# A transformer layer on eight cores: each 1 MB unit of weights loaded by two 512 KB transfers with 4 KB rows

## The edit

Each whole unit lies in DRAM as two blocks, one for each half of its columns, of 128 rows x 4 KB without gaps. SyncE issues two transfers for it, one after the other, into the left and the right half of the slot, each adding 16 to the slot's semaphore. The count that consumers wait for follows. The half units at the end stay one transfer each, now from a block without gaps.

```diff
+        def pieces(n):
+            return 1 if STREAM[n][0] == "end" else 2
+
         def raw_count(n):
-            return 16 * (n // RING + 1)
+            return 16 * sum(pieces(m) for m in range(n % RING, n + 1, RING))
...
                 if n >= RING:
                     sp.wait_ge(unit_done, n - RING + 1)
                 if kind == "end":
-                    src = w2_d[FB - 1, i, :, UNIT // 2 * j:UNIT // 2 * (j + 1)]
+                    sp.dma_start(raw_of(n), w2_d[FB - 1, i, j]).then_inc(raw_in[n % RING], 16)
                 else:
-                    src = source[kind][i, j]
-                sp.dma_start(raw_of(n), src).then_inc(raw_in[n % RING], 16)
+                    for half in range(2):
+                        part = slice(UNIT // 2 * half, UNIT // 2 * (half + 1))
+                        sp.dma_start(raw[:, n % RING, part], source[kind][i, j, half]).then_inc(raw_in[n % RING], 16)
...
+def halved(w):
+
+    w = w.reshape(w.shape[:-1] + (2, UNIT // 2))
+    return np.ascontiguousarray(np.moveaxis(w, -2, -3))
...
-            "ada": ada.reshape(NADA, AU, P, UNIT),
-            "qkv": np.ascontiguousarray(qkv[:, own]),
-            "wo": np.ascontiguousarray(wo_all[own]),
-            "w1": np.ascontiguousarray(w1_all[:, own]),
-            "w2": np.ascontiguousarray(w2_all[own[:OB]].transpose(1, 0, 2, 3)),
+            "ada": halved(ada.reshape(NADA, AU, P, UNIT)),
+            "qkv": halved(qkv[:, own]),
+            "wo": halved(wo_all[own]),
+            "w1": halved(w1_all[:, own]),
+            "w2": halved(w2_all[own[:OB]].transpose(1, 0, 2, 3)),
```

## The computation

```python
mod = silu(c) @ ada_w + ada_b
sh1, sc1, g1, sh2, sc2, g2 = split(mod, 6)
h = rmsnorm(x, ln1_g) * (1 + sc1) + sh1
o = swa_sink_mixer(h, a_w_qkv, ...)      # 16 query heads, 4 key heads, window of 128, chunks of 64
x = x + g1 * (o @ w_o)
h = rmsnorm(x, ln2_g) * (1 + sc2) + sh2
x = x + g2 * (square(relu(h @ mlp_w1)) @ mlp_w2)
```

## Baseline

| what | before |
|---|---|
| time, median of 2 runs | 722.69 us |
| the profiled execution's own time | 722.71 us |
| its span in the profile, core 4 (slowest; all cores 715.3 to 720.9) | 720.9 us |
| granted TensorE clock, mean of a core | 0.829 to 0.891 |
| busy: TensorE / VectorE / ScalarE / GpSimd | 82% / 77% / 46% / 8% |
| moved by DMA | 237.52 MB in 33260 packets, mean 329 GB/s |
| a 1 MB unit, issue to landing (median by kind of unit) | 11.8 to 14.0 us |
| chain that ended last: TensorE / DMA / VectorE / issue / ScalarE | 36% / 24% / 18% / 11% / 8% |

### Profiler output for the unedited kernel

How to read it: one execution, slowest core, us unless ns; L and a number is a source line. 1 busy time by engine, 2 the same in 40 slices (tenths; PEclk the granted TensorE clock), 3 DMA queues, 4 the chain that set the end, 5 groups by cost and what they waited for, 6 DMA issues and landing times.

```text
span 720.9 us, 6729 instructions; the slowest of 8 cores (715.3 to 720.9 us)
## 1 busy us (share of the span) xinstructions
PE 594.5 (82%) x2532; PEld 473.1 (66%) x2532; DVE 556.0 (77%) x425; ACT 328.4 (46%) x330; POOL 55.6 (8%) x49
## 2 busy tenths in 40 slices
PE   3489999888777748676853699999999999999997
PEld 3488878767555536454542477777777778777775
DVE  1895778977769998877887577887777577777777
ACT  3013131145453313333323375566656377777764
POOL 0020112140211000000015300000000000000000
PEclk9557777789799868997766999888888789999999
DMA  8999999999999999999999999999999989999994
GB/s 257 345 342 340 338 329 347 345 346 333 330 346 339 338 338 335 352 344 337 329 345 343 338 295 332 343 343 347 338 338 344 331 262 319 336 345 343 344 335 145
DMA packets 33260, 237.52 MB, mean 329 GB/s; under 512 B 3878, under 2 KB 3910, under 8 KB 4684
## 3 DMA queue, kind: packets, MB, share of 16 engines
q1 hardware_dynamic: 32976, 235.48, 96.7%
q10 hardware_dynamic: 252, 1.61, 0.8%
HBM read 236.56 MB, written 0.52 MB: 329 GB/s over the span
## 4 chain that ended last, share of the span: by engine, by line
PE 36%; DMA 24%; DVE 18%; issue 11%; ACT 8%; POOL 3%; POOLq 0%; SPq 0%; ACTq 0%; DVEq 0%
PE ps L332 11%; PE ps L326 10%; PE ps L327 10%; DMA raw<-in_qkv 8%; DMA raw<-in_wo 8%; DVE w_lo L677 7%; DVE acc L696 7%; ACT w_hi L504 6%; DMA raw<-in_ada 4%; DMA raw<-in_w 4%; PE ps L354 3%; POOL xt L907 2%; PE ps L401 2%; PE ps L413 1%; DVE acc L690 1%
## 5 line engine op out<-in xcount | busy, mean ns | idle before, releaser
L677 DVE TENSOR_TENSOR w_lo<-raw,w_hi 128x2048 fp32r<-128x2048 f32 (+1 forms) x138 | 308.9, 2258 | 122.3 <-ACT w_hi L504 101.3
L504 ACT CAST w_hi<-raw 128x2048 fp32r<-128x2048 f32 (+1 forms) x138 | 256.9, 1880 | 210.3 <-DMA raw<-in_qkv 108.1
L326 PE MATMUL ps<-w_hi,act_hi 128*128 128x512 f32 x448 | 197.8, 442 | 52.8 <-ACT w_hi L504 43.1
L327 PE MATMUL ps<-w_hi,act_lo 128*128 128x512 f32 x448 | 195.7, 437 | 0.0
L696 DVE SCALAR_TENSOR_TENSOR acc<-raw,cond,acc 128x1024 f32<-128x1024 f32 x154 | 190.0, 1284 | 6.9 <-DMA raw<-in_ada 5.6
L326 PEld LDWEIGHTS ps<-w_hi,act_hi 128*128 128x128 f32 x448 | 96.1, 215 | 81.3 <-issue 50.4
L332 PE MATMUL ps<-w_lo,act_hi 128*128 128x512 f32 x448 | 132.5, 424 | 9.5 <-DVE w_lo L677 9.5
L332 PEld LDWEIGHTS ps<-w_lo,act_hi 128*128 128x128 f32 x448 | 93.0, 211 | 36.4 <-DVE w_lo L677 16.6
L327 PEld LDWEIGHTS ps<-w_hi,act_lo 128*128 128x128 f32 x448 | 96.8, 216 | 20.4
L326 PE MATMUL ps<-w_hi,hid_hi 128*128 128x512 f32 x128 | 54.6, 427 | 0.8 <-ACT w_hi L504 0.5
L327 PE MATMUL ps<-w_hi,hid_lo 128*128 128x512 f32 x128 | 53.3, 416 | 0.0
(11 more groups left out here) (95 smaller groups left out, 272.8 us busy)
## 6 DMA issues: line engine op xcount, KB each, us to landing
raw<-in_w SPq DMA_DIRECT2D x94, 1024.0 KB, 11.8
raw<-in_ada SPq DMA_DIRECT2D x88, 1024.0 KB, 13.9
raw<-in_qkv SPq DMA_DIRECT2D x24, 1024.0 KB, 14.0
raw<-in_wo SPq DMA_DIRECT2D x16, 1024.0 KB, 13.8
raw<-in_w SPq DMA_DIRECT2D x4, 512.0 KB, 11.4
xt<-in_xt ACTq DMA_DIRECT2D x1, 1536.0 KB, 10.8
out_y<-y SPq DMA_DIRECT2D x2, 256.0 KB, 2.0
cols<-in_cols SPq DMA_DIRECT2D x1, 61.5 KB, 7.5
```

The source lines that it names most:

```text
L326: pe.matmul(ps[:, bank, :], hi[:, k, :], w_hi[:, w % SPLIT_HI, k, :], start=first and k == 0, stop=False)
L327: mm = pe.matmul(ps[:, bank, :], lo[:, k, :], w_hi[:, w % SPLIT_HI, k, :], start=False, stop=False)
L504: act.copy(flat(w_hi[:, w % SPLIT_HI, 0:chunks(m), :]), raw_of(m)).then_inc(hi_ok, 1)
L677: dve.tensor_tensor(flat(w_lo[:, w % SPLIT_LO, part, :]), raw_of(n), flat(w_hi[:, w % SPLIT_HI, part, :]).bitcast(F32), ALU.subtract).then ...
```

## Forecast, written ahead of the run

The prediction took the load queue, limited by the memory's rate for two cores, to bound the kernel. Extra packets cost nothing and one per cent better rate saves 6.9 us: 722.7 - 6.9 = 716 us, 8 in 10 between 697 and 727.

## Timing with the edit

The kernel now needs 1.9% more time.

| | before | with the change |
|---|---|---|
| time, median | 722.86 us (10 runs) | 736.20 us (11 runs) |
| ratio, 95% interval | | 1.0188 (1.0164 to 1.0211) |
| spans of the cores in the profile | 715.3 to 720.9 us | 727.1 to 732.4 us |
| GB/s of a core, 20 to 700 us | 336 to 339 | 331 to 333 |

The change makes the kernel 1.9% slower, 13.3 us.

What follows compares the result with a forecast made beforehand.

Steps and rivals of the forecast that it cites:

- What bounds the kernel: Load queue: its packets fill 96.7% of the engines' time, so it sets the end; one per cent of rate is 6.9 us.
- Earlier starts: Consumers of a unit: nothing starts earlier, because each still waits for both halves; no gain from this.
- The price of a packet: DMA engines: 4 KB packets need 163 ns where 338 GB/s allows 194, 31 ns to spare, so extra packets cost nothing.
- Shorter reads share the memory better: Memory shared by two cores: 4 KB reads may raise the load rate by an estimated one per cent, 6.9 us.
- the 350 GB/s beside it: Load stream: if shorter reads share memory distinctly better, 350 GB/s, stream 665 us, kernel 699 us; chance 3 in 10.
- The strongest way to slower: Load stream: if 4 KB packets give 317 GB/s when both cores read, 734 us, 45 more, kernel 768; chance 1 in 10.

## Looking back

### Why the prediction was wrong

The prediction was 716 us, between 697 and 727; the change takes 736.2 us, 13.3 more than before.

**The main cause.** A DMA engine spends a fixed 9 ns on each packet, and it spends it on top of the delays that it meets, not inside them. The load queue has no idle time to hide it in: the DMA share is 0.99 to 1.00 from 20 to 700 us, before and after. The packet records of the trace show it. The most frequent duration of a packet, its undelayed time, is 309 ns for 8 KB and 159 for 4 KB, so two of 4 KB take 9 ns more; what a packet takes beyond that is its delay. With 28,416 more packets on 16 engines that is 16.0 us, and 2.0 us more for the 4-byte packets of 9 ns that end 222 more transfers: 18.0 us of engine time. Of these, 2.3 us came back as slightly smaller delays and 3.5 us as less idle time, since the mean span of the cores grew by 12.1 us. The runs that set the number of packets by the row size alone show it as cause: with one transfer a unit as before, out of blocks without gaps, 4 KB rows cost 16.1 us and 2 KB rows 45.9 us over the unchanged kernel on the same chip, where 9 ns a packet gives 16.0 and 48.0.

**What bounds the kernel: right.** The prediction said that the load queue sets the end, and that one per cent of rate is worth 6.9 us. The rate of a core fell from 338 to 331 GB/s, 2.1%; by that rule 14 us, measured 13.3.

**Earlier starts: right.** It said that nothing starts earlier, because a unit's consumer waits for both halves, and the issues stay off the path. A pair of issues takes 0.80 to 1.15 us where one took 0.33, and the DMA share stays at 1.00.

**The price of a packet: this step failed.** It took the 401 GB/s at which one core read 4 KB rows while its neighbour was nearly idle, made 163 ns a packet of it, held that against the 194 ns that 338 GB/s allow for 4 KB, and concluded that "an engine can carry 4 KB packets with 31 ns to spare". The 163 ns was well read: the 96 packets of that microsecond took 162.7 ns in the mean, and undelayed it is 159. But the 194 ns are no pace set from outside with room in it. They are, to within the 1% by which the engines were not full, half of 384 ns, the mean of an 8 KB packet, and this is 309 ns of the engine's own time plus 75 ns of delay. The spare time was the delay itself, and it comes again with every packet: 4 KB packets take 159 + 37 = 196 ns in the mean. To treat two costs as the larger of both, where they add up, turned a loss of 2% into extra packets that "cost nothing". That the delay has to do with the core beside it, as the prediction supposed, is left open: in six of seven cores that loaded on for 6 to 13 us after the other core of their pair had stopped it fell, from 50 to 90 ns for 8 KB to 4 to 28, but the queue also runs empty there.

**Shorter reads share the memory better: wrong.** The one per cent that made 716 us of 723, and the 350 GB/s beside it, for which there was no row, needed clearly smaller delays. For the same 8 KB they were 75 ns before and 74 after; on another chip 80 with 4 KB rows and 81 with 2 KB rows. Of the Trainium skill (DMA: Bandwidth & Descriptors, "iDMA fabric") the prediction cited about 702 GB/s for two cores that both stream 4 KiB rows. Here, with all eight cores loading, a core moved 331 to 333 GB/s with the change, and 324 to 333 with 4 KB rows in transfers of 1 MB on the chips of the later runs, so at most 666 for a pair: the measurement decides, and this case doesn't bear that figure out.

**The strongest way to slower: the right side, the wrong size.** It gave 768 us if the 317 GB/s at which core 4 read for 3 us near its end, mostly the 4 KB rows of its last half units, were the price of 4 KB packets. It named two other readings of that figure, the queue running dry and the 8 KB pitch. The nearest one is a third: stretches of 3 us scatter that much. Before the change, with 8 KB rows, nine of 60 such stretches of that core from 200 to 380 us carry 317 GB/s or less. The pitch (the distance between rows in DRAM) does cost something. The 4 KB packets of the half units took 216.6 ns in the mean over all cores, and with the half units in blocks without gaps the last 512 of a core took 199.4. A kernel that read each unit's two halves one after the other, in rows of 4 KB lying 8 KB apart, lost 5.0%, where one transfer of 4 KB rows out of gapless blocks lost 2.2% on the same chip. The first of these also has two transfers a unit, which cost nothing measurable elsewhere (741.9 against 742.6 us).

**The chances.** The prediction gave 0.6 to a time within 2% of before, and the measured ratio of 1.0188 just falls there. It had no mechanism for a loss of that size: its sum gave a gain, its only way to a loss gave 768 us, and its range ended at 727. That this chance fits is luck.

**A page that bears on it.** The Trainium skill (DMA: Bandwidth & Descriptors, "Why small descriptors are slow (HBM only)") names a fixed cost of about 3 cycles a packet on a bus inside the engine, and speaks of it for descriptors of 256 bytes. The trace agrees that there is a fixed cost a packet, and puts it at 9 ns, though no run shows that it is the one of that bus; at 4 KB and 8 KB it still counts, where every DMA engine is busy all the time. The 75 ns for each 2 KB are 27.3 GB/s an engine, 437 for 16, which agrees with the 435.2 GB/s that the same page of the Trainium skill works out for the 16 SBUF ports in its section "Where 436 GB/s comes from".

### What to carry to other kernels

Where the DMA share is 1.00, count the packets: each costs its fixed 9 ns here whatever its size. Among layouts that moved the same bytes out of blocks without gaps onto all 128 partitions, the one with the longest row was the fastest (8, 4 and 2 KB were run), and extra packets / 16 x 9 ns gave the loss to within some 2 us in the runs with one transfer a unit and to within 5 in the change itself. Before slack is read out of a mean duration, split the mean into the most frequent value and the rest: if the rest is delay, a longer own time won't fit into it. Halving a load by its columns cost 1.9% here with gapless blocks and 5.0% without them; halving it by partitions made the kernel 33% to 38% longer.

### What the runs showed of the hardware that was not expected

- A DMA engine's undelayed time on a packet follows one line over five sizes from 4 bytes to 12 KB, 9 ns plus 75 ns for each 2 KB, and 62% of the 8 KB packets and 80% of the 4 KB packets lie on it to within 2 ns, although all eight cores load at once. The remaining packets carry all of the delay: one 8 KB packet in ten takes 591 ns or more.
- The delay for the same bytes did not change with the length of the rows (74 to 75 ns for 8 KB on one chip, 80 to 81 on another). What causes it wasn't isolated.
- Rows of 4 KB read at a pitch of 8 KB, each half by a transfer of its own, took 1.050 of the unchanged kernel's time, and one core of each pair, not always the same, ended 2.8 to 17.4 us after the other. One execution alone, in which all four odd cores were the slower ones, would have misled. It wasn't isolated further.
- Two transfers of 64 partitions instead of one of 128 gave 8 KB packets of 519 ns in the median and 1003.8 us (971.5 to 1012.1) against 732.7. The cause is open.
- The count of transfers, 448 against 226, showed no cost that these runs can measure (741.9 against 742.6 us, with intervals of 7 and 9 us either way); the 2.0 us that its 4-byte packets take in the records lie inside them.
